# Attention in a decoder trunk: the order of the weighing and the turning matmuls inside one step of TensorE

## The diff under test

In TensorE's step the weighing of unit u-3 is issued before the turn of unit u-2 (and before the one transpose of step 6), where it came after them. The programs of the other engines, and all waits inside `turn` and `weigh`, stay as they are.

```diff
             for u in range(NU + 4):
                 if u < NU:
                     scores(u)
+                if 3 <= u < NU + 3:
+                    weigh(u - 3)
                 if 2 <= u < NU + 2:
                     turn(u - 2)
                 if u == 6:
 
                     pe.wait_ge(kc_ready, 1)
                     tr(bank[4][0:HD, 0:NC], kc_n[:], ident[0:NC, 0:NC]).then_inc(kcT_done, 1)
-                if 3 <= u < NU + 3:
-                    weigh(u - 3)
                 for i in range(NT):
```

## The program it belongs to

```python
# FoX, per block of 128 queries
logits = (jnp.einsum('bqhd,bkhd->bhqk', qb, k).astype(jnp.float32) * scale
          + cq[..., None] - c[:, :, None, :])
p = masked_softmax(logits, s_idx[None, :] <= t[:, None])
return jnp.einsum('bhqk,bkhd->bqhd', p.astype(v.dtype), v)
...
# NSA: compressed, selected and window branch, gated and added
out = gb[..., 0:1] * o_c + gb[..., 1:2] * o_s + gb[..., 2:3] * o_w
...
x = x + jnp.concatenate([o_nsa, o_ssd, o_fox], axis=-1) @ w_out[layer]
```

## Where the time went without the edit

| What | Number |
|---|---|
| Time, median of 3 runs | 2257.27 us (2253.5 to 2258.12) |
| The profiled execution's own time | 2250.68 us |
| Its span in the profile | 2249.1 us |
| TensorE busy, whole span | 2081.1 us (93%) |
| VectorE busy, ScalarE busy | 1323.4 us (59%), 1085.8 us (48%) |
| Attention, first layer, 212 to 285 us | TensorE busy 67.15 us, VectorE 41.82, ScalarE 36.39, granted clock 0.88 |
| Attention, second layer, 980 to 1052 us | TensorE busy 66.57 us, VectorE 41.17, ScalarE 31.32, granted clock 0.95 |
| Turns of neighbouring units, one key block | start at 994.23, 994.82 and 995.55 us |
| The same, two key blocks | start at 1005.83, 1006.82 and 1008.24 us |
| The same, four key blocks | start at 1042.17 and 1044.04 us |
| TensorE's wait in the second attention for ScalarE's copy (L1113 for L1628) | 2.6 us in all, 5 times |

### One profiled run, no edit

One profiled execution on the slowest core, in us unless ns is written; L12 is line 12 of the kernel. 1 busy time (PEld: TensorE's weight loads), 2 busy tenths in 40 slices (PEclk: granted clock), 3 DMA queues, 4 the chain that ended last, 5 costly groups with the idle time before them and its releaser, 6 DMA issues.

```text
span 2249.1 us, 30646 instructions
## 1 busy us (share of the span) xinstructions
PE 2081.1 (93%) x10838; PEld 1740.4 (77%) x10839; DVE 1323.4 (59%) x1456; ACT 1085.8 (48%) x1233; POOL 209.0 (9%) x206
## 2 busy tenths in 40 slices
PE   6988988999999799788969999999999999999996
PEld 5985787888888689477857788787878878788785
DVE  4445555544544353655379755788866587655654
ACT  3342534434534233544237645677754476545543
POOL 2122000000000003300131000101010010000000
PEclk9997989999999899988969999999999999999998
DMA  9220027755664530201449864799975499754852
GB/s 184 69 66 1 1 76 253 242 196 168 206 198 138 93 124 6 61 1 57 169 162 385 315 237 154 253 383 343 362 275 186 168 352 334 272 196 157 289 187 67
DMA packets 234503, 415.30 MB, mean 185 GB/s; under 512 B 30564, under 2 KB 114608, under 8 KB 234416
## 3 DMA queue, kind: packets, MB, share of 16 engines
q1 hardware_dynamic: 229168, 403.63, 53.0%
q0 software_dynamic: 5248, 10.54, 2.1%
HBM read 402.24 MB, written 16.87 MB: 186 GB/s over the span
## 4 chain that ended last, share of the span: by engine, by line
PE 75%; DVE 10%; issue 5%; DMA 4%; ACT 4%; SPq 1%; POOL 0%; DVEq 0%; ACTq 0%; POOLq 0%
PE bank L925 18%; PE bank L927 18%; PE bank L926 18%; DMA b_e_w<-in_moe_w_dram 4%; PE bank L1354 3%; PE bank L1355 3%; DVE b_e_w_lo L2413 2%; PE bank L1113 2%; PE bank L1378 2%; PE bank L1379 2%; DVE b_e_w_lo L2419 1%; PE bank L1104 1%; PE bank L1077 1%; PE bank L1095 1%; PE bank L1036 1%
## 5 line engine op out<-in xcount | busy, mean ns | idle before, releaser
L2413 DVE TENSOR_TENSOR b_e_w_lo<-b_e_w,b_e_w_hi 128x2048 fp32r<-128x2048 f32 (+1 forms) x194 | 405.9, 2109 | 86.4 <-ACT b_e_w_hi L1770 85.8
L1770 ACT ACTIVATE b_e_w_hi<-b_e_w 128x2048 fp32r<-128x2048 f32 (+1 forms) x192 | 338.8, 1770 | 110.5 <-PE bank L927 69.7
L925 PE MATMUL bank<-b_e_w_hi,b_e_xT 128*128 128x512 f32 (+1 forms) x768 | 294.1, 383 | 11.3 <-DVE b_e_part L2448 8.6
L927 PE MATMUL bank<-b_e_w_hi,b_e_xT 128*128 128x512 f32 (+1 forms) x768 | 289.7, 377 | 0.0
L926 PE MATMUL bank<-b_e_w_lo,b_e_xT 128*128 128x512 f32 (+1 forms) x768 | 289.5, 377 | 0.0
L2419 DVE TENSOR_TENSOR b_e_w_lo<-b_e_w,b_e_w_hi 128x2048 fp32r<-128x2048 f32 (+1 forms) x96 | 202.4, 2108 | 47.1 <-ACT b_e_w_hi L1776 47.0
L1776 ACT ACTIVATE b_e_w_hi<-b_e_w 128x2048 fp32r<-128x2048 f32 (+1 forms) x96 | 170.4, 1775 | 81.9 <-PE bank L927 62.5
L925 PE MATMUL bank<-b_w_hi,b_hT_hi 128*128 128x256 f32 (+2 forms) x576 | 181.5, 315 | 3.1 <-DVE b_hT_lo L1894 3.1
L925 PEld LDWEIGHTS bank<-b_e_w_hi,b_e_xT 128*128 128x128 f32 x768 | 146.8, 191 | 45.2 <-DVE b_e_w_lo L2413 10.2
L926 PE MATMUL bank<-b_w_lo,b_hT_hi 128*128 128x256 f32 (+2 forms) x576 | 181.7, 315 | 0.0
L927 PE MATMUL bank<-b_w_hi,b_hT_lo 128*128 128x256 f32 (+2 forms) x576 | 181.0, 314 | 0.0
(11 more groups left out here) (419 smaller groups left out, 3995.0 us busy)
## 6 DMA issues: line engine op xcount, KB each, us to landing
b_e_w<-in_moe_w_dram SPq DMA_DIRECT2D x244, 1024.0 KB, 7.5
b_f_w<-in_ffn_w_dram SPq DMA_DIRECT2D x88, 512.0 KB, 5.2
b_e_w<-in_moe_w_dram SPq DMA_DIRECT2D x48, 512.0 KB, 4.0
b_f_w<-in_ffn_w_dram SPq DMA_DIRECT2D x22, 1024.0 KB, 4.9
b_w_raw<-in_w_in_dram SPq DMA_DIRECT2D x6, 1552.0 KB, 7.0
b_wo_raw<-in_w_out_dram SPq DMA_DIRECT2D x8, 1024.0 KB, 7.5
b_w_raw<-in_w_in_dram SPq DMA_DIRECT2D x4, 1560.0 KB, 12.2
b_w_raw<-in_w_in_dram SPq DMA_DIRECT2D x4, 1536.0 KB, 13.4
```

The lines of the kernel that those rows point to most:

```text
L925: mm(dst, ah, bh, start=start, stop=False)
L927: return mm(dst, al, bh, start=False, stop=stop)
L1770: fn(e_w13_hi[:, q, :, 0:w], e_w13[:, q, :, 0:w], ACT.Copy).then_inc(f_hi, 1)
L2413: tt(e_w13_lo[:, q, :, 0:w], e_w13[:, q, :, 0:w], e_w13_hi[:, q, :, 0:w].bitcast(F32), ALU.subtract).then_inc(f_lo, 1)
```

## A guess before measuring

TensorE was taken to set the pace in attention, with a loop of turn, copy, weigh and next turn lengthening its steps. Losses of 29 us over two layers, cut to 24, gave 2281 us, range 2267 to 2293.

## On the chip

Change in run time: +1.8%.

The change makes the kernel slower: 2290.62 us (median of 4 runs, 2285.9 to 2303.35) against 2255.43 us, ratio 1.0178 with a 95% interval of 1.0154 to 1.0202. Run once more in a second set it was 2284.84 us against 2247.96, ratio 1.0144 (1.0111 to 1.0177). The quotients of these medians are 1.0156 and 1.0164, a loss of 35.2 and 36.9 us; by the two ratios it is 40 and 32 us. The forecast was 24. The profiled execution of the kernel after is the slowest of its four, 2303.35 us, so that what its trace shows is more than the median loss.

What follows compares the result with a forecast made beforehand.

Steps and rivals of the forecast that it cites:

- That a loop closes through turn, copy and weighing, and that the kernel gets slower: Attention steps: turn, copy, weigh, next turn take 2.37 us at four blocks against 1.87; slower by over 0.2%, chance 0.92.
- The sum, 24 us: Two layers of attention: step losses sum to 29 us; about a fifth of steps lose little, so 24 us remain.
- the units with four blocks: Four-key-block steps over two layers: 16 NSA units lose 0.50 us each, 8 FoX units 0.25 each.
- the 1.87 us step of the widest scores: Four-block attention step before the change: turn 0.44 us, weigh 0.82, then scores, 1.87 us in all without a wait.
- The narrower units: Attention units over two layers: 24 at one block lose about 0.3 us each, 48 at two or three blocks 0.25.
- The loss at two blocks: Two-block attention steps, ScalarE copying: loop about 1.47 us against a mean of 1.2, so 0.25 us lost per unit.
- The clock: Not-slower case in attention: clock rises from 0.88 and 0.95 to full, returning about 8 + 3 us; 2256 us.
- Nothing behind attention absorbs it: After attention: the projection starts from attention's last output, so nothing there can absorb the loss.

## Afterwards

### Why the prediction was right in its direction and too small

**Main cause.** With the weighing of unit u-3 ahead of the turn of unit u-2, each weighing needs a copy whose turn was issued only one scores' length earlier, and the next turn has to wait behind that weighing. Turn, copy, weighing and next turn form a closed loop of 2.33 us at four key blocks, where most steps of the kernel before took 1.58 to 1.88 us. The loop and the gaps that it leaves on TensorE, in which its clock falls, cost the whole of the loss, 35.2 and 36.9 us between the medians of two sets: with the weighing still ahead of the turn but of unit u-4, whose copy has a step more, the kernel took 2251.82 us against 2249.4 (ratio 1.001, 0.9987 to 1.0033).

**How it splits.** The loop costs most in the first NSA steps, which have four-block weighings and short scores. In the kernel before such a step took 989.01 - 987.43 = 1.58 us from turn to turn:

```profile
987.43 0.61 PE L1104 MATMUL bank<-b_ident,b_prob 128*128 128x128 f32 x4
...
989.01 0.61 PE L1104 MATMUL bank<-b_ident,b_prob 128*128 128x128 f32 x4
```

With the change these steps, too, take 2.33 us. Steps timed from one unit's first scores matmul to the next, each at full clock in both kernels, are longer by about 6.3 us a layer, and the tail behind the last scores by 3.0 us (9.1 against 6.1). For some units only kernels with one part of the change, or with small matmuls in the gaps, had the step at full clock; three units had none and count as nothing. So the loop costs about 2 x 9.3 = 18.6 us, an estimate. Its largest part was also measured alone: with only the four-block units weighed ahead of the turn, the first attention stretch took 7.0 us more at nearly the same clock (0.86 against 0.87), where the count by steps gives 13.6 / 2 = 6.8 us.

The profiled execution lost 48.4 us in its attention stretches. The remaining 30 us are put down to the lower clock: TensorE ran 123 us of the two stretches at 1.2 GHz instead of 42. By subtraction that is 30 / 81 = 0.37 us for each such us, an estimate. Two runs bear it out. With small bf16 matmuls put into the gaps the clock stayed at 0.87 and 0.88, and attention took 210.5 us instead of 231.4 in spite of the added work; 183.0 us of before, 18.6 of the loop and 2 x 4.4 as the price of these matmuls would make 210.4, an estimate. And one program, these matmuls in the old order, took 111.8 us in one layer at a clock of 0.76 and 94.9 us in the other at 0.91, which is 16.9 us for some 37 us more at 1.2 GHz, or 0.46 us for each.

The profiled execution was the slowest of its four. Between the medians the loss is 35.2 and 36.9 us; less the 18.6 us of the loop that leaves 17 to 18 us for the clock, an estimate, so that in a usual execution the two weigh about the same.

**Point by point.**

- *That a loop closes through turn, copy and weighing, and that the kernel gets slower*: right. The round at four key blocks was forecast at 2.37 us and measured 2.33, which is in part luck: from turn to copy it was 0.64 us where 0.81 were forecast, and from weighing to the next turn 0.94 where 0.82 were, so that two errors cancelled. 0.81 us was the distance in the kernel before, where the loop was open.
- *The sum, 24 us*: as a price of the loop alone it was too high, 24 us against about 18.6, and it came as near to the measured loss as it did because this surplus stood in for a part of the clock, which had no term. What was mis-sized is what a round costs at each width. At full clock the units with four blocks cost about 13.6 us in both layers where 10 were forecast. I had compared the loop with the 1.87 us step of the widest scores, but the first NSA steps have short scores with wide weighings (1.58 us, so 0.75 us lost three times a layer), and the last units have no scores behind them at all. The narrower units cost much less than forecast, in about: one block 1.4 us instead of 7.2, two blocks 0.5 instead of 6, three blocks 3.0 instead of 6.
- *The loss at two blocks*, forecast at 0.25 us a unit from a loop through ScalarE's copy: this term was wrong in kind. ScalarE copies there behind the exponentials of a later unit in its own order, and these wait for scores and maximum. The kernel before already stepped by that chain (0.98 and 1.42 us in turn), and taking the turn out from ahead of the weighing does not lengthen it: 1.00 us steps stayed 1.00 us. With the weighing of unit u-4, which wants the copy a step later, such a step fell to 0.78 us. I took the loop of the change for the binding one although the trace of the kernel before showed TensorE already waiting for that copy.
- *The clock*: this is the step that failed. The sum had no term for it, and gaps on TensorE were allowed only to do good, as a chance that the clock goes to full and gives 11 us back. It went the other way, from 0.87 and 0.90 to 0.72 and 0.75 in the two attention stretches, and cost about 30 us in the profiled execution, more than the loop itself, and some 17 us between the medians. The Trainium skill, "TensorE: Matmul & The Clock Gate", section "A second HAM failure mode: psum-queue depth-cycling", tells of another kernel in which frequent micro-idles of TensorE between groups of matmuls let its clock go back and forth between the two levels. The trace of the change agrees: its waits in attention are of at most 1.5 us, the clock falls and rises several times in each stretch, and 123 us are at 1.2 GHz. That of the kernel with only the four-block units changed shows that such gaps need not do it: its clock was 0.86.
- *Nothing behind attention absorbs it*: right. The output projection takes 45.5 us in both layers of the kernel after, and 47.0 and 45.5 us before. Outside attention the profiled execution lost another 4 us, 3.0 of them between its two attention stretches, where the granted clock was 0.95 against 0.96.

What stays open is when the clock falls. The whole change had a drop from NSA steps 17 and 18 on in each of four attention stretches; with only the four-block units changed, which has the same 0.75 us losses there, there was none in two. And the clock also fell without the loop: 0.76 in one layer of the old order with small matmuls added. So that the gaps bring the clock down is shown for the change as a whole, whose clock came back once they were filled or gone, and not for one kind of gap.

### What to carry to other kernels

In an engine's in-order program, the consumer of a hand-off belongs behind the producer of the next one, or a full step later: if it comes directly ahead of it, turn, copy and use close into a loop, and what it costs beyond the old step is idle time. Price such a loop against each step that it replaces, not against one typical step, and look whether another engine's order already binds there. And allow for gaps on TensorE twice: once as idle time and once as slower matmuls around them. Here a loss of about 19 us at full clock became 35.2 and 36.9 us between the medians, and 48 us in the attention stretches of the slowest execution.

### What the runs showed of the hardware that was not expected

- Fifteen and sixteen waits for copies in a stretch, the longest 1.5 us and 7.7 and 7.4 us in all, with TensorE busy for 106.2 of 117.4 us in the first, came with a granted clock of 0.72 and 0.75. Before there were four and five such waits, and the clock was 0.87 and 0.90.
- With two to four small bf16 matmuls a step in front of the waiting weighings the clock was 0.87 and 0.88. They do not hold it up by themselves: in the old order it was 0.76 and 0.91 with them. There they cost 4.4 us in the layer at 0.91.
- The same program can differ by 16.9 us between its two layers by the clock alone (0.76 and 0.91).
